# Laying out the first loads of a decoder step block by block in memory

## The chip, the cores and the metric

The kernel runs on the 8 cores of one Trainium2 chip. Each core has a matmul engine (TensorE, PE in the profile), a vector engine (VectorE, DVE), an activation engine (ScalarE, ACT), a general engine (GpSimd, POOL) and a queue engine (SyncE, SP) that here issues nearly all loads. Sixteen DMA engines per core move data between memory (HBM) and the on-chip memory SBUF with its 128 partitions. The metric is the device time of one execution in microseconds, taken on the slowest core.

## The reference

One layer of a hybrid decoder on a prompt of 512 tokens and 8 single-token samples, model width 1024, all in float32:

```
xn = rmsnorm(x, n_mix_pre)
q, fp, iv, og, lx, ly, ga, gb = split(xn @ w_in)            # w_in: 1024 x 8192
o     = hgrn2(silu(q), 1 - f, iv, log f)    with f from fp  # matrix state per head
out_a = (rmsnorm(o) * silu(og)) @ w_pa
h     = rglru(causal_conv(lx), gates wa, wx)                # linear recurrence
out_b = (gelu(ly) * h) @ w_pb
x     = x + rmsnorm((sigmoid(ga) * out_a + sigmoid(gb) * out_b) @ w_o)
gate, up = split(rmsnorm(x) @ w_fi)
x     = x + rmsnorm((silu(gate) * up) @ w_fo)
```

The outputs are x of both groups and the new recurrent states.

## The kernel before

Every core computes 64 of the 512 prompt rows as its own, with two sample rows, and for the recurrences it recomputes the projections of the rows before its own, in a window of 512 tokens. All large weights are cut by the host into 77 units of 128 partitions x 2048 float32 (1 MB, 8 KB per partition), in the order of use; one array `wts[77, 128, 2048]` holds them. The units 0 to 3 are the columns `iv` (values), 4 to 11 those of `lx` and `fp`, then come the other projections, the output weights and the feed-forward part.

Matmuls in full float32 precision are made from rounded parts: ScalarE writes the high part (`xgh` of x, `wh` of a unit, lines 491 and 468), VectorE or GpSimd subtracts it to get the low part (`xgl`, line 823; `wl`, line 295), and TensorE multiplies high x high, low x high and high x low (lines 1262 for the values, 1306, 1366).

x arrives transposed, as eight k-tiles `XT[:, k]` of 128 partitions (channels) x 512 tokens, 2 KB per partition. The order of the loads is written out by hand in the program of SP: first `prm` (small parameters), then in turn x0, piece 0 of unit 0, x1, piece 1, x2, piece 2, x3, piece 3, x4, x5, unit 1, x6, x7, unit 2, then x by token (`xtok`, 2 MB), the small `xo`, `ident`, `later` and `first`, unit 3, the gate weights `gw` and the masks. A piece of unit 0 is 512 of its 2048 columns (`FIRST_PIECES`), so it is one k-tile of the first unit. All these go through one queue, and each load has its own semaphore.

ScalarE takes them in a fixed order too: x0 (line 491), piece 0 (line 468), x1, piece 1, x2, piece 2, x3, piece 3, x4 to x7, then the two halves of unit 1. VectorE follows with the low parts in the same order. TensorE starts unit 0 as soon as x0 and piece 0 have their low parts, works through 4 k-tiles x 4 token tiles, and then needs unit 1 with x4 to x7. The semaphores `x_in{k}`, `first_in{k}` and `raw_in{place}` count the landings.

In host memory before the change, x is laid out as [128 partitions, 8 k-tiles, 512], so one k-tile is 128 rows of 2 KB, one every 16 KB. A piece of unit 0 is 128 rows of 2 KB, one every 8 KB. The units from 1 on are read whole, as one block of 1 MB each.

Of the kernel before, what the change touches and what calls it, by code (L numbers as in the profile page):

```python
# [28 lines left out]
P = 128  # L29
# [47 lines left out]
FIRST_PIECES = tuple((i * 512, (i + 1) * 512) for i in range(4))  # L77
# [38 lines left out]
def low_count(u):  # L116

    return 2 * (u // PARTS + 1) + (2 if u % PARTS == 0 else 0)
# [37 lines left out]
        self.wait()  # L156


def decoder(nc, wts, xt_in, xo_in, xtok_in, prm_in, gw_in, later_in, first_in, gains_in, ident_in, masks_in, shg_in,
            y_out, hg_p, hg_s, tail_out):  # L160
    with ExitStack() as ctx:
        def sb(name, shape, dt=F32):
            return ctx.enter_context(nc.sbuf_tensor(name, shape, dt))
# [3 lines left out]
        def E(name):  # L167
            if name not in sems:
                sems[name] = ctx.enter_context(nc.semaphore(name))
            return sems[name]  # L170

        raw = sb("raw", [P, RAWS, UNITW])
# [7 lines left out]
        xt = sb("xt", [P, 8 * W])  # L180
# [45 lines left out]
        XT = xt[:, 0:KT * SEQ].rearrange("p (k t) -> p k t", k=KT)  # L226
# [44 lines left out]
        def row_half(ap, hf):  # L271
            return ap[:, hf * 512:(hf + 1) * 512]
# [9 lines left out]
        def raw_unit(u):  # L282
            s = RAW_PLACES[u][0]
            if s < RAWS:
                return raw[:, s]
            if s in PLACE_LRU:
                return xt[:, 4 * W * PLACE_LRU.index(s):][:, 0:UNITW]
            return late[:, (4 if s == PLACE_WINDOW else 9) * D:][:, 0:UNITW]
# [8 lines left out]
        def used(eng, u):  # L297

            eng.wait_ge(E("unit_used"), u + 1)
# [48 lines left out]
        @block.sync  # L348
        def _(eng):
            def unit(u):  # L350

                place, before = RAW_PLACES[u]
                if before is not None:
                    eng.wait_ge(E(f"lo_ready{before % PARTS}"), low_count(before))
                elif place in PLACE_LRU:
                    eng.wait_ge(E("scan_done"), KT - 2 * (place == PLACE_LRU[0]))
                elif place == PLACE_WINDOW:
                    used(eng, U_Q - 1)
                elif place == PLACE_QUERIES:
                    eng.wait_ge(E("o_done"), 1)  # L360
                eng.dma_start(raw_unit(u), wts[u]).then_inc(E(f"raw_in{place}"), 16)

            eng.dma_start(prm[:], prm_in).then_inc(E("prm_in"), 16)
            for k in range(KT):
                eng.dma_start(XT[:, k], xt_in[:, k]).then_inc(E(f"x_in{k}"), 16)
                if k < len(FIRST_PIECES):
                    c0, c1 = FIRST_PIECES[k]
                    eng.dma_start(raw[:, 0, c0:c1], wts[0][:, c0:c1]).then_inc(E(f"first_in{k}"), 16)
                if k == 5:
                    unit(1)  # L370
            unit(2)
            eng.dma_start(XTOK[:], xtok_in).then_inc(E("xtok_in"), 16)
            eng.dma_start(XOWN, xo_in).then_inc(E("xown_in"), 16)
            eng.dma_start(ident[:], ident_in).then_inc(E("id_in"), 16)
            eng.dma_start(later[:], later_in).then_inc(E("later_in"), 16)
            eng.dma_start(first[:], first_in).then_inc(E("first_col_in"), 16)
            unit(3)
            eng.dma_start(gw[:], gw_in).then_inc(E("gw_in"), 16)
            eng.dma_start(KO[:, 0:MASKW // NH], masks_in).then_inc(E("masks_in"), 16)
            for u in range(4, NU):  # L380
                unit(u)
                if u == U_Q + 4:

                    eng.wait_ge(E("gates_done"), KT)
                    eng.dma_start(SS, shg_in).then_inc(E("ss_in"), 16)

            for hf in range(2):
                eng.wait_ge(E("y_ready"), hf + 1)
                eng.dma_start(y_out[:, hf * 512:(hf + 1) * 512], row_half(TB_, hf)).then_inc(E("y_out"), 16)
            eng.wait_ge(E("y_out"), 16 * 2)  # L390
# [408 lines left out]
        def _(eng):  # L799
# [3 lines left out]
            def low(u):  # L803

                if u >= NU:
                    return
                (_, c1), (c2, c3) = PIECES
                eng.wait_ge(E("hi_ready"), high_count(u, 0))
                o = make_low(eng, u, pool_cols(u), c1)
                if not pool_cols(u):  # L810
                    o.then_inc(E(f"lo_ready{u % PARTS}"), 1)
                eng.wait_ge(E("hi_ready"), high_count(u, 1))
                make_low(eng, u, c2, c3).then_inc(E(f"lo_ready{u % PARTS}"), 1)
# [783 lines left out]
def _channels(a):  # L1597

    a = np.asarray(a)
    return np.moveaxis(a.reshape(a.shape[:-1] + (KT, P)), (-1, -2), (0, 1))  # L1600
# [67 lines left out]
```

## Time and profile before

| what | before |
|---|---|
| device time, median of 3 runs | 410.25 us (410.23 to 411.1) |
| span of the profiled execution, slowest core (6) | 409.4 us |
| spans of the other cores | 401.9 to 409.2 us |
| TensorE busy in it | 377.1 us (92%) |
| VectorE, ScalarE, GpSimd busy | 332.6, 261.1, 86.2 us |
| bytes moved by DMA | 90.62 MB, mean 221 GB/s |

The span goes from the first to the last instruction on a core. The profile has no other time for that execution; the timed runs lie 0.83 to 1.7 us above the span. A wait is put down to the line that ended it. The clock that TensorE was granted is given as a share of full speed (2.4 GHz; 0.50 is the lower level of 1.2 GHz).

### The profile page before, as it was taken

What the parts mean: (1) busy time and instruction counts of PE and PEld (TensorE: products, weight loads), DVE (VectorE), ACT (ScalarE), POOL (GpSimd) and SP (SyncE); (2) the same over time, 40 slices, a digit from 0 to 9 for tenths busy, and PEclk for the clock granted to TensorE, in tenths of its full rate; (3) what the DMA queues carried; (4) which work ended last, traced back from release to release, by engine and by line L of the source; (5) the groups of instructions that cost most, each with busy time, mean ns of one, the idle gap of its engine ahead of it and who ended that gap; (6) DMA issues with size and microseconds to landing.
All of it is one profiled execution on the core that took longest, in us unless ns stands there. A gap on an engine that the chain in (4) does not pass through costs nothing. (4 is left out here: it accounts for less than half of the span.)

```text
span 409.4 us, 5069 instructions; the slowest of 8 cores (401.9 to 409.4 us)
## 1 busy us (share of the span) xinstructions
PE 377.1 (92%) x1804; PEld 263.3 (64%) x1804; DVE 332.6 (81%) x520; ACT 261.1 (64%) x360; POOL 86.2 (21%) x101
## 2 busy tenths in 40 slices
PE   0949999999999999998999899989969999999984
PEld 0838887888888888855656566655535555565552
DVE  1551943769979889799999987799978999998893
ACT  3457633375485485268876677667679877867781
POOL 0000920100101102023945723095600000000010
PEclk9988999999999999999999999999998999999998
DMA  7999382212203202288997644599999999999962
GB/s 140 271 329 326 118 283 86 90 55 104 103 2 103 104 10 93 104 237 299 299 317 251 240 150 159 195 324 316 345 327 338 332 343 352 335 348 335 344 243 100
DMA packets 14592, 90.62 MB, mean 221 GB/s; under 512 B 1933, under 2 KB 2317, under 8 KB 4261
## 3 DMA queue, kind: packets, MB, share of 16 engines
q1 hardware_dynamic: 14055, 87.87, 64.5%
q0 software_dynamic: 512, 2.43, 1.7%
q8 instruction: 14, 0.23, 0.2%
q14 instruction: 11, 0.09, 0.1%
HBM read 88.40 MB, written 1.89 MB: 221 GB/s over the span
## 5 line engine op out<-in xcount | busy, mean ns | idle before, releaser
L468 ACT ACTIVATE wh<-raw 128x1024 fp32r<-128x1024 f32 (+1 forms) x100 | 98.7, 1033 | 55.2 <-PE bank L1306 22.5
L295 DVE TENSOR_TENSOR wl<-raw,wh 128x1024 fp32r<-128x1024 f32 (+2 forms) x100 | 112.9, 1169 | 22.6 <-ACT wh L468 22.1
L1366 PE MATMUL bank<-wh,turned 128*66 128x512 f32 x272 | 86.4, 399 | 2.8 <-POOL wl L295 1.1
L1366 PEld LDWEIGHTS bank<-wh,turned 128*66 128x66 f32 x272 | 36.9, 138 | 28.8 <-issue 2.5
L1366 PE MATMUL bank<-wl,turned 128*66 128x512 f32 x136 | 54.1, 398 | 0.0
L1306 PE MATMUL bank<-xgh,wh 128*128 128x512 f32 x128 | 52.2, 408 | 0.0
L1306 PE MATMUL bank<-xgh,wl 128*128 128x512 f32 x128 | 49.9, 390 | 0.0
L1306 PE MATMUL bank<-xgl,wh 128*128 128x512 f32 x128 | 49.9, 390 | 0.0
L295 POOL TENSOR_TENSOR wl<-raw,wh 128x320 fp32r<-128x320 f32 x17 | 35.8, 2107 | 55.9 <-ACT wh L468 55.9
L295 DVE TENSOR_TENSOR wl<-xt,wh 128x1024 fp32r<-128x1024 f32 (+1 forms) x36 | 42.0, 1200 | 4.1 <-ACT wh L468 4.0
L468 ACT ACTIVATE wh<-xt 128x1024 fp32r<-128x1024 f32 x36 | 36.1, 1050 | 11.4 <-PE bank L1366 7.4
L1366 PE MATMUL bank<-wh,xoh 128*66 128x512 f32 x80 | 32.6, 407 | 2.0 <-DVE wl L295 2.0
L1366 PE MATMUL bank<-wh,xol 128*66 128x512 f32 x80 | 31.5, 394 | 0.0
L1366 PE MATMUL bank<-wl,xoh 128*66 128x512 f32 x80 | 31.5, 393 | 0.0
L1262 PE MATMUL bank<-wh,xgh 128*128 128x512 f32 x32 | 14.6, 458 | 15.5 <-DVE wl L295 15.5
L1306 PEld LDWEIGHTS bank<-xgh,wl 128*128 128x128 f32 x128 | 24.0, 188 | 5.1
L1306 PEld LDWEIGHTS bank<-xgl,wh 128*128 128x128 f32 x128 | 24.1, 188 | 5.0 <-issue 0.2
L1306 PEld LDWEIGHTS bank<-xgh,wh 128*128 128x128 f32 x128 | 24.0, 188 | 5.0 <-issue 0.2
L1366 PEld LDWEIGHTS bank<-wl,turned 128*66 128x66 f32 x136 | 18.8, 138 | 13.1 <-issue 0.4
L428 POOL COPY tail<-conv_mem 128x3 f32<-128x3 f32 x8 | 5.1, 644 | 100.2 <-DVE conv_mem L923 85.6
L295 DVE TENSOR_TENSOR wl<-late,wh 128x1024 fp32r<-128x1024 f32 (+1 forms) x20 | 23.2, 1190 | 2.1 <-ACT wh L468 2.0
L468 ACT ACTIVATE wh<-late 128x1024 fp32r<-128x1024 f32 x20 | 20.0, 1050 | 7.5 <-DMA late<-in_wts 3.8
(242 smaller groups left out, 665.2 us busy)
## 6 DMA issues: line engine op xcount, KB each, us to landing
raw<-in_wts SPq DMA_DIRECT2D x48, 1024.0 KB, 9.8
xt<-in_wts SPq DMA_DIRECT2D x18, 1024.0 KB, 12.1
late<-in_wts SPq DMA_DIRECT2D x10, 1024.0 KB, 10.9
xt<-in_xt SPq DMA_DIRECT2D x8, 256.0 KB, 9.5
V<-in_xtok SPq DMA_DIRECT2D x1, 2048.0 KB, 23.6
raw<-in_wts SPq DMA_DIRECT2D x4, 256.0 KB, 7.8
gw<-in_gw SPq DMA_DIRECT2D x1, 1024.0 KB, 23.5
gw<-in_shg SPq DMA_DIRECT2D x1, 1024.0 KB, 6.7
```

The lines of the kernel that those rows point to most:

```text
L295: return eng.tensor_tensor(wl[:, u % PARTS, c0:c1], raw_unit(u)[:, c0:c1], wh[:, u % PARTS, c0:c1].bitcast(F32), SUB)
L428: cp(tail[:, n, 3:6], xp[:, SEQ:SEQ + CW - 1])
L468: act(wh[:, u % PARTS, c0:c1], raw_unit(u)[:, c0:c1], AF.Copy).then_inc(E("hi_ready"), 1)
L1262: o = mm(banks[4 * hf + t], x[:, k, cols], w[:, kk * 512:(kk + 1) * 512], start=k == 0 and n == 0, stop=k == KT - 1 and n == 2)
L1306: o = mm(main_bank(i), w[:, cols], x[:, k], start=k == 0 and n == 0, stop=k == KT - 1 and n == 2)
L1366: o = mm(bank[0:M], x[:, k], w[:, kk * width:(kk + 1) * width], start=start and kk == 0 and n == 0, stop=stop and kk == 3 and n == 2)
```

## The change

The host writes x k-tile by k-tile, [8, 128, 512], so that `xt_in[k]` is one block of 256 KB. The first unit is taken out of `wts` and written piece by piece as an array of its own, `w0[4, 128, 512]`, so that `w0_in[k]` is one block of 256 KB as well. The remaining units stay as they were, in `wts[1:]`, and are read with the index `u - 1`. The tiles on chip, the order of the loads and the semaphores are the same, and the order of instructions on every engine is the same as before.

```
-def decoder(nc, wts, xt_in, xo_in, xtok_in, ...
+def decoder(nc, wts, w0_in, xt_in, xo_in, xtok_in, ...
...
-                eng.dma_start(raw_unit(u), wts[u]).then_inc(E(f"raw_in{place}"), 16)
+                eng.dma_start(raw_unit(u), wts[u - 1]).then_inc(E(f"raw_in{place}"), 16)
...
             for k in range(KT):
-                eng.dma_start(XT[:, k], xt_in[:, k]).then_inc(E(f"x_in{k}"), 16)
+                eng.dma_start(XT[:, k], xt_in[k]).then_inc(E(f"x_in{k}"), 16)
                 if k < len(FIRST_PIECES):
                     c0, c1 = FIRST_PIECES[k]
-                    eng.dma_start(raw[:, 0, c0:c1], wts[0][:, c0:c1]).then_inc(E(f"first_in{k}"), 16)
+                    eng.dma_start(raw[:, 0, c0:c1], w0_in[k]).then_inc(E(f"first_in{k}"), 16)
                 if k == 5:
                     unit(1)
...
+    first_unit = np.ascontiguousarray(wts[0].reshape(P, len(FIRST_PIECES), -1).transpose(1, 0, 2))
...
-            "wts": wts, "xt": np.ascontiguousarray(_channels(win)),
+            "wts": wts[1:], "w0": first_unit, "xt": np.ascontiguousarray(_channels(win).transpose(1, 0, 2)),
```

## Rows read from the trace of the kernel before

**Rows 1.** Page, busy time, share of the span and instructions of TensorE, core 6.

```profile
PE 377.1 (92%) x1804; PEld 263.3 (64%) x1804; DVE 332.6 (81%) x520; ACT 261.1 (64%) x360; POOL 86.2 (21%) x101
```

**Rows 2.** Spans and mean granted clock of cores.

```profile
core 0: 401.9 us, clock 0.993
core 1: 409.2 us, clock 0.986
...
core 3: 407.5 us, clock 0.985
core 4: 407.2 us, clock 0.983
...
core 6: 409.4 us, clock 0.983
```

**Rows 3.** Waits of TensorE on core 6: us in total, times, longest.

```profile
PE bank L1262 <- DVE wl L295: 15.5, 2, 10.3
```

**Rows 4.** Timeline of core 6, 0 to 30 us: start us, duration us, engine, line.

```profile
1.20 0.42 SPq L365 DMA_DIRECT2D xt<-in_xt  x1
...
4.02 0.72 ACT L491 ACTIVATE xgh<-xt,prm 128x512 fp32r<-128x512 f32 x1 [1.79 <-DMA xt<-in_xt]
...
8.89 0.63 ACT L468 ACTIVATE wh<-raw 128x512 fp32r<-128x512 f32 x1 [4.14 <-DMA raw<-in_wts]
...
10.29 0.80 PE L1262 MATMUL bank<-wh,xgh 128*128 128x512 f32 x1 [10.29 <-DVE wl L295]
...
14.47 0.63 ACT L468 ACTIVATE wh<-raw 128x512 fp32r<-128x512 f32 x1 [1.39 <-DMA raw<-in_wts]
...
23.37 1.33 ACT L491 ACTIVATE xgh<-xt,prm 128x512 fp32r<-128x512 f32 x2 [5.46 <-DMA xt<-in_xt]
...
28.10 0.79 PE L1262 MATMUL bank<-wh,xgh 128*128 128x512 f32 x1 [5.19 <-DVE wl L295]
```

**Rows 5.** Timeline of core 0, first matmul of unit 1.

```profile
23.93 0.50 PE L1262 MATMUL bank<-wh,xgh 128*128 128x512 f32 x1 [0.77 <-DVE wl L295]
```

**Rows 6.** Windows of cores 6, 1, 4: engines' busy us; last: PEclk, DMA share, GB/s.

```profile
core 6: us, PE busy (x) PEld busy (x) DVE busy (x) ACT busy (x) POOL busy (x), PEclk, DMA share, GB/s
2.00:8.00 6.00, 0.00 (x0) 0.00 (x0) 0.75 (x1) 0.94 (x3) 0.00 (x0) 1.00 0.85 116
8.00:14.00 6.00, 3.71 (x10) 2.98 (x11) 4.15 (x6) 3.95 (x6) 0.00 (x0) 1.00 0.93 281
28.00:34.00 6.00, 5.90 (x14) 4.64 (x15) 3.82 (x14) 2.67 (x4) 0.00 (x0) 0.51 1.01 280
34.00:40.00 6.00, 6.00 (x29) 4.93 (x28) 0.00 (x0) 5.86 (x11) 0.00 (x0) 1.00 1.01 381
...
core 1: us, PE busy (x) PEld busy (x) DVE busy (x) ACT busy (x) POOL busy (x), PEclk, DMA share, GB/s
2.00:8.00 6.00, 0.00 (x0) 0.00 (x0) 0.82 (x2) 1.57 (x4) 0.00 (x0) 1.00 0.88 174
8.00:14.00 6.00, 5.32 (x17) 4.26 (x18) 3.48 (x6) 3.50 (x6) 0.00 (x0) 1.00 0.98 257
34.00:40.00 6.00, 6.00 (x28) 4.96 (x27) 0.00 (x0) 5.86 (x10) 0.00 (x0) 1.00 1.02 376
...
core 4: us, PE busy (x) PEld busy (x) DVE busy (x) ACT busy (x) POOL busy (x), PEclk, DMA share, GB/s
2.00:8.00 6.00, 0.00 (x0) 0.00 (x0) 1.15 (x2) 1.69 (x5) 0.00 (x0) 1.00 0.90 223
8.00:14.00 6.00, 5.74 (x14) 4.50 (x15) 4.34 (x7) 4.07 (x7) 0.00 (x0) 1.00 1.02 283
34.00:40.00 6.00, 6.00 (x28) 4.98 (x27) 0.39 (x4) 5.88 (x12) 0.35 (x1) 1.00 0.94 339
```

**Rows 7.** Windows of core 6, two of the first in steps of 2 us.

```profile
6.00:8.00 2.00, 0.00 (x0) 0.00 (x0) 0.00 (x0) 0.00 (x0) 0.00 (x0) 1.00 1.02 119
...
10.00:12.00 2.00, 1.71 (x4) 1.43 (x5) 1.88 (x4) 1.90 (x4) 0.00 (x0) 1.00 1.00 361
```

More of the change, by code:

```diff
@@ L156, in then_wait, with decoder @@
         self.wait()
-def decoder(nc, wts, xt_in, xo_in, xtok_in, prm_in, gw_in, later_in, first_in, gains_in, ident_in, masks_in, shg_in,
+def decoder(nc, wts, w0_in, xt_in, xo_in, xtok_in, prm_in, gw_in, later_in, first_in, gains_in, ident_in, masks_in, shg_in,
             y_out, hg_p, hg_s, tail_out):
```

## Prediction
> **What bounds the kernel now.** I read the page's busy times first, then the spans of the cores, the waits of TensorE (PE), the timeline of the first 30 us, and last the windows of the DMA traffic. TensorE is busy for 92% of the span of the slowest core, core 6 [rows 1], so the time is its work plus its few waits. The time that counts is that of the slowest core, and the cores differ: 401.9 us on core 0 against 409.2 on core 1 and 409.4 on core 6 [rows 2]. They execute the same instructions, so the difference is waiting or clock. On core 6 the largest wait of TensorE is for the first weights, 15.5 us in two pieces, the longer 10.3 us [rows 3]. The two pieces are seen in the timeline [rows 4]: the first matmul starts at 10.29 us, after ScalarE had waited until 8.89 us for the first piece of weights, and the first matmul of unit 1 starts at 28.10 us after another 5.19 us of waiting. That second start comes 4.7 us after x6 (the load of k-tile 6 of x) released ScalarE at 23.37 us: ScalarE rounds x6 and x7, then the two halves of unit 1, and VectorE follows with the low parts, all in one chain. So two landings set the start-up: that of the first piece of unit 0, and that of x6, x7 and unit 1, which stand behind all twelve loads that the change touches.
>
> What a late start costs is seen by comparing cores. On core 0 the same matmul of unit 1 starts at 23.93 us after a wait of 0.77 us [rows 5], and its span ends 401.9 - 23.93 = 378.0 us later. On core 6 it is 409.4 - 28.10 = 381.3 us. The 3.3 us between them are nearly explained by the clock: from 28 to 34 us core 6 was granted 0.51 of full speed [rows 6], that is about the lower level of 1.2 GHz, after 5.19 us in which TensorE had idled; 6 us at about half speed lose 2.9 us. So every microsecond by which unit 1 starts earlier reaches the end of the span, and 2.9 us more may come back where the idle stretch gets short enough.
>
> **Why the loads are late.** The twelve loads are 256 KB each, eight of x and four of the first unit. SP issues x0 at 1.20 us in 0.42 us and goes on with the others behind it, while x0 itself is taken up by ScalarE only at 4.02 us [rows 4]; so from 2 us on the queue is not short of work. Yet between 2 and 8 us core 6 moves 116 GB/s with its DMA engines 0.85 busy, core 1 moves 174 and core 4 223; between 8 and 14 us the three move 281, 257 and 283; and between 34 and 40 us, when only contiguous 1 MB units and the like are loaded, 381, 376 and 339 [rows 6]. A busy engine that moves little is a packet that waits for memory. The bytes from 2 to 14 us (6 x (116 + 281) = 2382 KB on core 6) are just those of the first eight changed loads with prm (2.18 MB) and most of x4, so all of this traffic but prm reads 2 KB rows at a step of 16 KB (x) or 8 KB (unit 0).
>
> **The change part by part.** No instruction is added, removed or moved on any engine: the same twelve loads are issued in the same place by the same queue, with 128 rows of 2 KB each, into the same tiles. Only the addresses in memory differ: one block of 256 KB instead of 128 rows spread over 2 MB (x) or 1 MB (unit 0). I count the issue on SP at the same 0.42 us: 128 rows are described as before, and from the second load on the packets wait behind earlier bytes, not for an issue, so a dearer or cheaper one by some tenths would be covered by them. The units 1 and up keep their layout under a shifted index: zero. The other loads and all arithmetic stay: zero, with no cover needed.
>
> What is left is the pace of the twelve loads, which the trace of before does not show in the new layout. Bounds: at the low end the layout does not matter and the gain is nothing, since the same strided rows move at 361 GB/s between 10 and 12 us with the engines 1.00 busy, against 119 GB/s with 1.02 busy between 6 and 8 us [rows 7]; a step in memory alone doesn't forbid full pace. At the high end the twelve loads go at the pace of the contiguous units. Core 6 then moves its 2382 KB at 381 GB/s in 6.3 us instead of 12 and gains 5.7 us; core 1 moves 6 x (174 + 257) = 2586 KB at 376 GB/s in 6.9 us and gains 5.1; core 4 moves 6 x (223 + 283) = 3036 KB at 339 GB/s in 9.0 us and gains 3.0. The spans become 403.7, 404.1 and 404.2.
>
> The new loads share one property with each row: contiguous as the units are, short rows at the very start as the pieces are. So I take the pace halfway between a core's own mean from 2 to 14 us and its contiguous pace. Core 6: mean 198, halfway 290, 2382 KB in 8.2 us, gain 3.8, span 405.6. Core 1: mean 215, halfway 296, 8.7 us, gain 3.3, span 405.9. Core 4: mean 253, halfway 296, 10.3 us, gain 1.7, span 405.5. Core 3, at 407.5 the next of the others [rows 2], is below these with a gain of 1.6 or more. Core 1 decides: 405.9 us. The median of the runs shown, 410.25, lies 0.85 us above the profiled span of 409.4, and I add the same: **406.8 us**.
>
> I leave the clock's 2.9 us out of the sum: the first matmul comes earlier too, by about as much as unit 1 does, so the idle stretch of 5.19 us stays about as long. VectorE and ScalarE are not in the way of an earlier start: between the landings ScalarE waits 1.39 us before the work at 14.47 us and 5.46 us before x6 [rows 4]. What is late next is unit 1 itself, which lands behind x5 in the same queue and whose two halves ScalarE and VectorE must pass after x7.
>
> A rule speaks against the change. The Trainium skill (Perfetto Trace Analysis, "Contiguity and DMAs") says that for a DMA contiguity matters only along an SBUF partition's line; the rows stay 2 KB there before and after, so by that rule the sum is zero and the time 410.25. The row of 361 GB/s agrees with it, the rows from 2 to 8 us leave it open.
>
> **The rivals.** *No change.* The slow first 8 us belong to the start itself (every core and its neighbours begin at once, at 116 to 223 GB/s on these three cores), not to the addresses. For it: 361 GB/s on strided rows two microseconds after the slow stretch. Against it: the mean from 8 to 14 us, still mostly strided, stays 56 to 119 GB/s under the contiguous pace on all three cores. Time: 410.25, and 409.4 to 411.1 with a new draw of who waits for whom.
>
> *More than forecast.* The full contiguous pace gives 404.2 + 0.85 = 405.0; if unit 1 then follows unit 0 with a gap as on core 0 (0.77 us), the stretch at 0.51 goes too: 405.0 - 2.9 = 402.1.
>
> *Slower.* Sixteen DMA engines that read inside one block of 256 KB at a time stand closer together in memory than on rows spread over 1 or 2 MB, and could get in each other's way all through the twelve loads instead of for 6 us. For it: the stretch from 28 to 34 us, in which small blocks such as xo, ident and the masks are loaded, moves only 280 GB/s where the next moves 381 [rows 6]. Its price: if core 6 stayed at 116 GB/s until 14 us, 6 x (281 - 116) = 990 KB would be left over, 3.5 us at 281 GB/s, and unit 1 would start that much later: 409.4 + 3.5 + 0.85 = 413.8. It decides from the point at which the mean pace from 2 to 14 us falls below 198 GB/s; at the 280 of the small blocks it doesn't.
>
> **How the numbers follow.** Forecast, 405.0 to 409.3: 0.38. More than forecast, under 405.0: 0.14. No change, within 0.2% (0.8 us, about what a measurement of this kernel can tell from nothing): 0.26. Slower: 0.22. Faster is the sum of the first two, 0.52. The range for 8 in 10 goes from 402.0 (full pace with the clock back) to 412.5 (two thirds of the slower rival's price), which leaves out about 0.05 below and 0.12 above. The forecast's own range is 405.0 to 409.3.
>
> **What would show it.** Right: between 2 and 8 us the slow cores move well over 116 and 174 GB/s; the first piece of unit 0 releases ScalarE before 8.89 us on core 6; the first matmul of unit 1 stands near 24 to 25 us; the rest after it still takes 378 to 381 us. Wrong in its first step: the pace from 2 to 8 us stays at 116 to 223 GB/s. Wrong in its second: TensorE starts sooner, but x6 and unit 1 land when they did, and the wait before unit 1 grows by what the first wait lost. Wrong in its third: unit 1 starts sooner and the rest takes longer, for instance because the weights of the last part, not TensorE, set its pace.

## The result and the profile after

The changed kernel takes 406.25 us (median of 4 runs, 405.15 us the lowest and 414.24 the highest) against 410.51 us (410.23 to 411.1, also 4 runs) for the kernel before beside it. The ratio, without that highest run, is 0.9899, with a 95% interval of 0.9877 to 0.992. On another chip the same pair gave 0.9915 (0.9884 to 0.9947). On the two chips of the layout experiments below, cores 4 to 7 ran at a lower granted clock in every run, those of the kernel before too, so times are set only beside the kernel before on the same chip, and the reading there rests on cores 0 to 3.

The page of the changed kernel, core 2, the slowest, against [rows 1]; then the spans of cores, against [rows 2]:

```profile
PE 375.2 (93%) x1804; PEld 260.9 (64%) x1804; DVE 332.4 (82%) x520; ACT 260.7 (64%) x360; POOL 87.1 (22%) x101
```

```profile
core 0: 401.0 us, clock 0.993
core 1: 401.3 us, clock 0.987
core 2: 404.7 us, clock 0.994
core 3: 401.3 us, clock 0.989
core 4: 400.8 us, clock 0.987
...
core 6: 404.2 us, clock 0.991
```

In these two executions core 1 gave back 7.9 us, core 6 5.2, core 0 0.9. Which core is the slowest has changed, and the best one has hardly moved: the change lifts the cores that started late.

The windows of the first 20 us on cores 6, 1 and 4, with that from 28 to 34 us on core 6 (the last three columns are the granted clock, the share of the DMA engines and GB/s), against [rows 6]:

```profile
core 6: us, PE busy (x) PEld busy (x) DVE busy (x) ACT busy (x) POOL busy (x), PEclk, DMA share, GB/s
2.00:8.00 6.00, 0.00 (x0) 0.00 (x0) 1.27 (x2) 1.79 (x5) 0.00 (x0) 1.00 0.81 208
8.00:14.00 6.00, 5.78 (x18) 4.67 (x19) 4.43 (x8) 4.45 (x8) 0.00 (x0) 1.00 1.05 328
14.00:20.00 6.00, 6.00 (x28) 4.95 (x28) 2.49 (x4) 2.41 (x4) 0.00 (x0) 1.00 1.03 328
28.00:34.00 6.00, 6.00 (x29) 4.95 (x28) 0.00 (x0) 4.46 (x8) 0.00 (x0) 1.00 1.02 335
...
core 1: us, PE busy (x) PEld busy (x) DVE busy (x) ACT busy (x) POOL busy (x), PEclk, DMA share, GB/s
2.00:8.00 6.00, 0.38 (x1) 0.39 (x2) 1.44 (x2) 2.01 (x5) 0.00 (x0) 1.00 0.87 207
8.00:14.00 6.00, 6.00 (x19) 4.71 (x19) 4.79 (x7) 4.81 (x8) 0.00 (x0) 1.00 1.04 330
...
core 4: us, PE busy (x) PEld busy (x) DVE busy (x) ACT busy (x) POOL busy (x), PEclk, DMA share, GB/s
2.00:8.00 6.00, 0.63 (x2) 0.54 (x3) 1.44 (x2) 1.57 (x4) 0.00 (x0) 1.00 0.86 223
8.00:14.00 6.00, 6.00 (x21) 4.75 (x20) 4.59 (x7) 4.73 (x8) 0.00 (x0) 1.00 1.01 320
```

The three cores now load alike, where they moved 116, 174 and 223 GB/s in the first stretch before. From 2 to 8 us they stay slower than from 8 to 14 us (207 to 223 against 320 to 330 GB/s) in the new layout too: that part of the slow stretch is not the layout's, and its cause is not shown.

The timeline of core 6, first 23 us, against [rows 4]:

```profile
5.23 0.72 ACT L491 ACTIVATE xgh<-xt,prm 128x512 fp32r<-128x512 f32 x1 [3.00 <-DMA xt<-in_xt]
...
6.81 0.63 ACT L468 ACTIVATE wh<-raw 128x512 fp32r<-128x512 f32 x1 [0.86 <-DMA raw<-in_w]
...
8.22 0.80 PE L1262 MATMUL bank<-wh,xgh 128*128 128x512 f32 x1 [8.22 <-DVE wl L295]
...
17.99 1.34 ACT L491 ACTIVATE xgh<-xt,prm 128x512 fp32r<-128x512 f32 x2 [3.59 <-DMA xt<-in_xt]
...
22.73 0.50 PE L1262 MATMUL bank<-wh,xgh 128*128 128x512 f32 x1 [1.71 <-DVE wl L295]
```

The first piece of weights is there 2.1 us sooner and so is the first matmul; x6 is taken up 5.4 us sooner (17.99 against 23.37 us), and unit 1 starts 5.4 us sooner. The wait before it has shrunk from 5.19 to 1.71 us, and no stretch at half clock follows any more: from 28 to 34 us the granted clock is 1.00 where it was 0.51, and from 20 to 36 us it is 1.00 on all eight cores. On all eight cores unit 1 now starts between 22.11 and 22.93 us, where it was 23.93 to 28.10.

Not all of that arrived at the end. Core 6 should have won 5.4 us and 2.9 us of clock and won 5.2. Of the 3.1 us between, a new wait before unit 3 took 1.55 us and one at a later place 0.8 us; the rest was not traced. Core 2 shows the first of them. Its timeline at the first matmuls of unit 1 and of unit 3 (unit 3 adds to the banks `gra` and `gix`, which unit 2 began), and VectorE's work ahead of the latter:

```profile
22.11 0.50 PE L1262 MATMUL bank<-wh,xgh 128*128 128x512 f32 x1 [2.11 <-DVE wl L295]
...
36.31 0.18 DVE L864 RECIPROCAL rt<-rt 128x4 f32<-128x4 f32 x1 [9.80 <-ACT rr L482]
...
37.95 0.37 DVE L848 TENSOR_SCALAR sp<-sp 128x8 f32<-128x8 f32 x1
...
43.21 3.52 DVE L295 TENSOR_TENSOR wl<-raw,wh 128x1024 fp32r<-128x1024 f32 x3
...
45.65 0.50 PE L1262 MATMUL gra<-wh,xgh 128*128 128x512 f32 x1 [1.45 <-DVE wl L295]
```

VectorE waits 9.80 us for the row scales (ScalarE makes them from x by token, which it takes up at 28.60 us), then spends 5 us in short parameter instructions (from line 848 on), and only then makes the low part of unit 3. Before, TensorE came late enough on the slow cores 1 and 6 to have no wait here; now core 2 waits 1.45 us. And the last part holds waits too, those of TensorE on core 2 from 325 us on:

```profile
PE bank L1366 <- DVE wl L295: 1.3, 1, 1.3
PE bank L1522 <- DVE late L1166: 1.0, 1, 1.0
```

The first is for the low part of a weight unit. The second is for VectorE's row work, which stands in its order behind such low parts. From 325 us on ScalarE waits 10.7 us in all for units to land, and with half the bytes (below) these waits are gone: the weights come late.

### The profile page after: what moved, and what is told of

Same layout as the page of the kernel before. It is cut to its first block and busy times, and to the rows that moved or that the text cites. A ratio compares the mean times of both kernels' runs of the same rounds, so it can differ in the third digit from the quotient of the medians.

```text
span 404.7 us, 5069 instructions; the slowest of 8 cores (400.8 to 404.7 us)
## 1 busy us (share of the span) xinstructions
PE 375.2 (93%) x1804; PEld 260.9 (64%) x1804; DVE 332.4 (82%) x520; ACT 260.7 (64%) x360; POOL 87.1 (22%) x101
## 5 line engine op out<-in xcount | busy, mean ns | idle before, releaser
L1262 PE MATMUL bank<-wh,xgh 128*128 128x512 f32 x32 | 13.4, 417 | 9.6 <-DVE wl L295 9.6
```

The lines of the kernel that those rows point to most:

```text
L1262: o = mm(banks[4 * hf + t], x[:, k, cols], w[:, kk * 512:(kk + 1) * 512], start=k == 0 and n == 0, stop=k == KT - 1 and n == 2)
```

## The experiments

### Which part of the layout: x alone, unit 0 alone, padded rows, far rows

Each of these but the last was built and run on two chips. The edits here and below are shown without the ends of lines that do not change, and `...` stands for lines left out.

Only x by k-tile (against the changed kernel):

```
-  eng.dma_start(raw[:, 0, c0:c1], w0_in[k])
+  eng.dma_start(raw[:, 0, c0:c1], w0_in[:, c0:c1])
...
-  first_unit = np.ascontiguousarray(wts[0].reshape(P, len(FIRST_PIECES), -1).transpose(1, 0, 2))
+  first_unit = np.ascontiguousarray(wts[0])
```

> Only x is laid out by k-tile; the pieces of unit 0 are 2 KB rows at a step of 8 KB again. Both theories of the layout (steps of 8 and 16 KB set many engines on the same places of memory; or any reading in separate rows is slow) expect a part of the gain of 4.2 us: x is 8 of the 12 loads, so about two thirds, 407.5 us, with 2 to 8 us at 180 to 210 GB/s on the slow cores. If the start alone decided, it would be 410.3.

> x by k-tile alone, once more. From the first traces, where one of two loads of the first unit took 2 to 3 us on every core that could be read, unit 1 started at 23.2 to 25.0 us: a ratio of 0.993 to 0.997, half of the gain.

Only unit 0 by piece:

```
-  eng.dma_start(XT[:, k], xt_in[k])
+  eng.dma_start(XT[:, k], xt_in[:, k])
...
-  "xt": np.ascontiguousarray(_channels(win).transpose(1, 0, 2)),
+  "xt": np.ascontiguousarray(_channels(win)),
```

> Only unit 0 is laid out by piece; x is read in 2 KB rows at a step of 16 KB again. Theory of the layout: a third of the gain or less, 409 us, since 4 of 12 loads change. Rival, that the first piece of unit 0 alone was the slow load: nearly the whole gain, 406.5 us.

> The first unit by piece alone, once more. From the first traces, where one load of 256 KB still took 1.6 to 2.5 us on every core that could be read and unit 1 started at 23.6 to 25.9 us with the clock at half on three of four: a ratio of 0.993 to 0.998, no more than x alone. If one side carried the whole gain, its kernel would show 0.990 and the other 1.000.

Padded, rows of 2 KB at steps of 18 KB and 10 KB:

```
-  eng.dma_start(XT[:, k], xt_in[k])
+  eng.dma_start(XT[:, k], xt_in[:, k * SEQ:(k + 1) * SEQ])
...
-  eng.dma_start(raw[:, 0, c0:c1], w0_in[k])
+  eng.dma_start(raw[:, 0, c0:c1], w0_in[:, c0:c1])
...
-  first_unit = np.ascontiguousarray(wts[0].reshape(P, len(FIRST_PIECES), -1).transpose(1, 0, 2))
+  first_unit = np.pad(wts[0], ((0, 0), (0, 2560 - UNITW)))
...
-  "xt": np.ascontiguousarray(_channels(win).transpose(1, 0, 2)),
+  "xt": np.pad(_channels(win).reshape(P, KT * SEQ), ((0, 0), (0, 4608 - KT * SEQ))),
```

> Neither x nor unit 0 is contiguous by load; both stay in rows of 2 KB, but the rows stand at steps of 18 KB (x) and 10 KB (unit 0) instead of 16 and 8 KB. Theory A, the power-of-two step is what makes engines collide: as the changed kernel, 406.3 us, 2 to 8 us at 207 to 231 GB/s on all cores. Theory B, one contiguous block is what counts: as before, 410.3 us, with cores at 116 to 223 GB/s.

> The padded kernel once more (rows of 2 KB at steps of 18 and 10 KB), on a chip whose two halves run alike. Theory A, the power-of-two step: 0.9% to 1.1% under the kernel before, like the changed kernel (ratio 0.9899 to 0.9915), unit 1 at 22 to 23.5 us on all cores. Theory B, one block per load: a ratio of 0.997 to 1.000.

Far, the same edit with rows of 16384 floats (64 KB) in both arrays:

```
...
+  first_unit = np.pad(wts[0], ((0, 0), (0, 16384 - UNITW)))
...
+  "xt": np.pad(_channels(win).reshape(P, KT * SEQ), ((0, 0), (0, 16384 - KT * SEQ))),
```

> Rows of 2 KB at a step of 64 KB for both x and unit 0, in arrays of their own. Theory A: worse than before, the same collisions or more on a larger power of two, 411 to 416 us, 2 to 8 us at 80 to 170 GB/s. Theory B: as before, 410 to 411 us. Rival, that separate arrays or shifted addresses made the gain and not the layout: 406.3 us.

What was measured, with the start-up read on cores 0 to 3 (on all eight for the changed kernel and the kernel before). "Longest wait" is, core by core, the longest that ScalarE waits for one load from piece 0 to x5. The last column is the mean span of cores 0 to 3 over all runs, less that of the kernel before beside it, with a 95% interval. The second start of the kernel before is that of a run below which differs from it only in the feed-forward loads.

| kernel | GB/s, 2 to 8 us | longest wait, us | start of unit 1, us | median, against the kernel before beside it | cores 0 to 3, us |
|---|---|---|---|---|---|
| before | 116 to 223; again 126 to 182 | 1.6 to 4.1; again 1.7 to 3.8 | 23.93 to 28.10; again 23.12 to 27.55 | | |
| changed | 207 to 231; again 198 to 231 | 0.6 to 1.6; again 0.5 to 1.6 | 22.11 to 22.93; again 21.93 to 23.15 | 406.25, 410.51; again 409.29, 411.88 | |
| x alone | 130 to 165; again 117 to 180 | 2.0 to 3.0; again 1.9 to 4.8 | 23.25 to 25.00; again 22.73 to 25.27 | 427.09, 430.08; again 426.64, 429.33 | -0.6 ± 0.9; again -0.9 ± 1.1 |
| unit 0 alone | 171 to 240; again 167 to 238 | 1.1 to 2.8; again 1.2 to 2.2 | 23.58 to 25.89; again 22.82 to 25.62 | 426.98, 430.08; again 428.45, 429.33 | -1.1 ± 0.8; again -1.9 ± 1.2 |
| padded | 210 to 228; again 216 to 229 | 0.8 to 1.0; again 0.6 to 1.1 | 22.38 to 23.51; again 22.56 to 22.88 | 425.3, 430.08; again 425.42, 429.33 | -1.9 ± 0.7; again -2.3 ± 1.1 |
| far | 169 to 201 | 0.9 to 1.3 | 23.74 to 24.27 | 425.86, 430.08 | -0.5 ± 0.8 |

The windows of core 0 and its first matmul of unit 1, padded; then the windows with x alone:

```profile
2.00:8.00 6.00, 0.39 (x1) 0.39 (x2) 1.35 (x2) 1.99 (x5) 0.00 (x0) 1.00 0.92 215
8.00:14.00 6.00, 6.00 (x20) 4.75 (x20) 4.49 (x7) 4.54 (x8) 0.00 (x0) 1.00 0.99 315
```

```profile
23.42 0.50 PE L1262 MATMUL bank<-wh,xgh 128*128 128x512 f32 x1 [2.81 <-DVE wl L295]
```

```profile
2.00:8.00 6.00, 0.00 (x0) 0.00 (x0) 0.75 (x1) 0.95 (x3) 0.00 (x0) 1.00 0.88 130
8.00:14.00 6.00, 3.91 (x11) 3.16 (x12) 3.80 (x6) 4.46 (x7) 0.00 (x0) 1.00 1.04 377
```

The padded kernel starts like the changed one, and no load of it is one block. So reading one contiguous block is not what helps; the step of 8 and 16 KB between the rows is what hurt, and 2 KB of padding does as well as the new layout. Both sides carry a part. The waits show it most plainly: with x alone, the longest is for a piece of unit 0, at its step of 8 KB, in all eight readings; with unit 0 alone it is for a k-tile of x, at its step of 16 KB, in all eight. It is mostly one load, among the first four after x0, that keeps ScalarE waiting for 1 to 5 us and holds up the fixed order behind it. With x alone the first stretch stays at 117 to 180 GB/s, lower than my expectation of 180 to 210; with unit 0 alone the rate is better at first, but three of four cores in the first run start unit 1 later than 24.8 us. Neither half reaches the changed kernel's 22.93 us on all cores.

The far kernel is a miss for the theory as I had put it: a larger power of two should have been worse than before and is better, 169 to 201 GB/s, between the two. On the spans of cores 0 to 3 its gain cannot be told from nothing. Its arrays stand apart as in the changed kernel, and it doesn't reach that kernel's start; with x alone unit 0 has an array of its own too, at the old step, and its pieces stay slow. So separate arrays alone are not the cause either. Why a step of 64 KB costs less than 8 and 16 KB is open. So is the share of each half in microseconds: by the medians unit 0 alone gave 3.1 us the first time and 0.9 the second, and the intervals of both halves overlap.

### Where the rest of the gain went

The changed kernel again, on a third chip, beside the kernels that follow:

> The changed kernel once more, beside the kernel before on this chip, as the reference for the others of this call. Start-up as in its first trace: all cores move 205 to 235 GB/s from 2 to 8 us, unit 1 starts at 22 to 23 us, a wait of 0.5 to 2 us at about 45 us before unit 3, and 1 to 3 us of waits of TensorE after 285 us on the slower cores. Time 1% under the kernel before.

409.29 us against 411.88, ratio 0.9915 (0.9884 to 0.9947); unit 1 starts at 21.93 to 23.15 us on the eight cores, with the wait before unit 3 as in the first trace but larger on the slowest core, 5 (407.3 us), and with the clock lost behind it. Its first matmuls of unit 3:

```profile
47.32 0.50 PE L1262 MATMUL gra<-wh,xgh 128*128 128x512 f32 x1 [2.65 <-DVE wl L295]
...
48.22 0.63 PE L1262 MATMUL gra<-wh,xgh 128*128 128x512 f32 x1
48.64 0.63 PE L1262 MATMUL gra<-wh,xgl 128*128 128x512 f32 x1
```

From 48.2 to 50 us the granted clock of this core is 0.50, and a matmul takes 0.63 us instead of 0.39: the new wait of 2.65 us brought back, in small, the loss that the change had taken away at 28 us.

Parameter work first on VectorE:

```
-            spread()
-            softplus()
+            softplus()
+            spread()
```

> The changed kernel with one more edit: VectorE does its small parameter work (softplus, about 6 us of short instructions) while it waits for x by token, not behind that wait, so that the low part of unit 3 is ready 5 us sooner. Theory, that a part of the start-up's gain was given back in a new wait before unit 3: that wait (0.6 to 2.0 us) is gone and the time is 0.5 to 1.5 us under the changed kernel. Rival, that the weights of the last 120 us set the end on the slow cores: the wait is gone, but the same time returns after 285 us, and the total stays within 0.3 us.

VectorE of core 0 in this kernel, from the parameter work to the low part of unit 3:

```profile
26.79 0.17 DVE L848 TENSOR_SCALAR sp<-sp 128x8 f32<-128x8 f32 x1
...
30.14 0.17 DVE L859 TENSOR_SCALAR prm<-prm 128x16 f32<-128x16 f32 x1
...
36.05 0.18 DVE L864 RECIPROCAL rt<-rt 128x4 f32<-128x4 f32 x1 [5.74 <-ACT rr L482]
...
37.16 2.35 DVE L295 TENSOR_TENSOR wl<-raw,wh 128x1024 fp32r<-128x1024 f32 x2
```

The parameter work lies in what was idle time, the low part of unit 3 is ready at 39.5 us, and no core shows a wait of TensorE from 30 to 60 us. The time is 406.41 us, ratio 0.9854 (0.9822 to 0.9885) to the kernel before, against 0.9915 for the changed kernel on the same chip. By the ratios that is 2.5 us (2.9 between the medians of all runs), above the 0.5 to 1.5 expected. The two intervals just touch, but the slowest of the four runs, 406.62 us, is under the fastest of the changed kernel there, 407.59. The wait of 2.65 us on the slowest core and the clock behind it (granted 0.57 from 48 to 52 us, an estimate of 1.7 us lost) are enough for that. The theory of the new wait stands; the rival, that the time returns later and the total stays within 0.3 us, does not. This version beats both kernels.

Half the bytes in the last part, by half the partitions (the other 64 keep older weights), on the changed kernel and, with `wts[u]`, on the kernel before:

```
-  eng.dma_start(raw_unit(u), wts[u - 1])
+  n = P // 2 if u >= U_FFN else P
+  eng.dma_start(raw_unit(u)[0:n], wts[u - 1][0:n])
```

> The changed kernel, but each of the 33 feed-forward units is loaded for 64 of its 128 partitions only (the rest of the tile keeps older weights), so the last 120 us ask for half the bytes. Theory, that late weights hold back the slow cores: all cores end 378 to 380 us after the start of unit 1, the slowest span is 402 or less, 2 to 3 us under the changed kernel. Rival, that the loss after 285 us is not the weights': no change within 0.5 us.

> The kernel before with the same halved feed-forward loads. Theory: its late start leaves the last part less pressed, so it gains at most 1 us, and the step from this kernel to the halved changed kernel is 6 to 8 us, as much as the start-up alone gained, against 4.3 between the full kernels. Rival: the step between the halved kernels is 4.3 us too.

Both came out slower than expected: 411.48 and 415.97 us, beside 411.88 for the kernel before. The edit did not do what it was for. Loads of 64 partitions keep the DMA engines almost as busy as full ones, and the last full unit ahead of them in the queue comes late: from 285 to 295 us core 7 (halved changed kernel) moves 159 to 167 GB/s with its DMA engines 1.00 to 1.01 busy. ScalarE waits 3.1 to 5.2 us for that unit on the eight cores, where the changed kernel has 1.5 at most, and TensorE of core 7 waits 4.06 us at 299 us, where from 50 us on core 2 of the changed kernel waits at most 1.3 us for a unit:

```profile
299.25 1.12 PE L1367 MATMUL bank<-wh,turned 128*66 128x512 f32 x2 [4.06 <-DVE wl L295]
```

The step between the two is 4.5 us; between the full kernels it was 4.3 on the first chip and 2.6 on this one. Since a loss of another kind was put in, that decides nothing. What can be read is the last part: from 325 us on that core has no wait of TensorE at all, and none of ScalarE for a landing.

Half the bytes by half the columns, on all partitions, from an array of their own (the other columns keep older weights):

```
-  eng.dma_start(raw_unit(u), wts[u - 1])
+  dst, src = (raw_unit(u)[:, 0:D], wf_in[u - U_FFN]) if u >= U_FFN else (raw_unit(u), wts[u - 1])
+  eng.dma_start(dst, src)
+  "wf": np.ascontiguousarray(wts[U_FFN:, :, 0:D])
```

> The changed kernel with each of the 33 feed-forward units loaded for half of its columns only, from an array of their own, on all 128 partitions (the other half keeps older weights): half the bytes in the last 120 us without the slow 64-partition form. Theory, late weights hold back the slow cores: TensorE's clock aside, no core loses more than 0.5 us against another after 310 us, the slowest span is 400 to 403, the time 1.5 to 3 us under the changed kernel on the same chip (ratio 0.983 to 0.987). Rival, the late loss has another cause: the ratio stays at 0.990 to 0.9915.

The windows from 330 to 370 us: first the changed kernel (core 2), then half the partitions (core 7), then half the columns (core 0):

```profile
330.00:370.00 40.00, 40.00 (x181) 23.84 (x180) 36.71 (x43) 29.37 (x38) 0.00 (x0) 1.00 1.00 339
```

```profile
330.00:370.00 40.00, 40.00 (x182) 23.89 (x181) 38.20 (x44) 30.51 (x38) 0.00 (x0) 1.00 0.82 188
```

```profile
330.00:370.00 40.00, 40.00 (x181) 23.84 (x180) 37.74 (x44) 31.29 (x40) 0.00 (x0) 1.00 0.56 189
```

Now the engines are 0.56 busy, and on cores 0 to 3 TensorE has no wait and ScalarE none for a landing from 325 us on: from the same matmul (the 1501st, at 325 to 334 us) to the end of the span these four take 73.56 to 73.59 us (the halved partitions gave 73.55 to 73.61 on all sixteen cores), where the eight cores of the changed kernel take 73.60 to 76.88 and those of the kernel before 74.00 to 76.55. So late weights do cost the slow cores up to 3.3 us, and they did so before the change: it is an old loss, not one that the change brought. The median was 420.23 us, against 429.33 for the kernel before and 425.42 for the padded kernel on that chip. The mean span of cores 0 to 3 fell by 5.2 ± 1.0 us against the kernel before (ten of its eleven runs; in the other these cores took over 442 us), that of the padded kernel by 2.3 ± 1.1; the changed kernel itself was not run there, so the size is an indication only.

## Why the prediction came out as it did, point by point

**What bounds the start.** Right. The landings of the first piece and of x6, x7 and unit 1 set the start-up, and both came earlier.

**The pace, halfway between strided and contiguous.** Forecast 290 GB/s on core 6 and 296 on cores 1 and 4 from 2 to 14 us; measured (208 + 328) / 2 = 268, (207 + 330) / 2 = 268 and (223 + 320) / 2 = 272. The term was too large by about a tenth, because from 2 to 8 us the new layout too reaches only 207 to 231 GB/s. The high end, the full contiguous pace of 339 to 381, was not reached. With the measured pace my own sum would have given gains of 3.1, 2.4 and 0.8 us; unit 1 gained 5.4, 3.4 and 2.9 us on cores 6, 1 and 4, where 3.8, 3.3 and 1.7 were forecast. So a mean pace was the wrong measure of when a load lands, and the gain on core 1 came out near the forecast only because the pace was set too high. On core 4, from the start to the point at which ScalarE took up x6, 5.5 MB moved before (266 GB/s over 20.62 us) and 4.6 MB after (258 over 17.74), where the loads up to x6 make 4.0 MB: before, bytes of later loads had moved while one of these was still out. What the change took away is the one load that came late, more than a low mean pace.

**The clock left out.** This step failed. I wrote that the first matmul comes earlier "by about as much as unit 1 does", so that the idle stretch stays. It came 2.1 us earlier on core 6 and unit 1 5.4 us; the wait fell to 1.71 us, and to 2.18 us or less on every core, and the stretch at half clock is gone everywhere. That is up to 2.9 us more, which I had given to the rival "more than forecast". My condition for it, a gap as short as core 0's 0.77 us, was too narrow: the clock stayed at 1.00 behind waits of 0.94 to 2.18 us.

**What follows unit 1 takes as long as before.** This step failed as well, and the other way. I had 378 to 381 us; core 2 takes 404.7 - 22.11 = 382.6. The wait before unit 3 (1.45 us there, 2.65 us with a stretch at half clock on the slowest core of the third chip) took the place of part of the wait removed, which the run with the parameter work first shows; and core 2 lost 3.3 us to late weights against the halved loads.

**The sum.** 405.9 us for the slowest span, 404.7 measured; 406.8 us for the time, 406.25 measured. The nearness owes something to luck: the two misses above, of 2 to 3 us each, cancel, and the 0.85 us that I added from span to time came out as 1.8 in the profiled execution (406.5 us over a span of 404.7).

**The rivals.** No change is excluded by the ratio and its interval. The rule of the Trainium skill (Perfetto Trace Analysis, "Contiguity and DMAs"), by which contiguity matters only along a partition's line, gave 410.25: the measurement went 4.0 us under it, though the padded kernel agrees with it in so far as one block was not needed. Slower by a compact block: not seen, the compact loads move 312 to 330 GB/s from 8 to 14 us on the eight cores.

The mechanism that I gave ("contiguous as the units are") was a wrong reading of a right row: what the rows of 8 and 16 KB steps suffer from is their step. That the packets wait for memory, as I wrote, no run shows apart from any other place on the way. The Trainium skill (DMA: Bandwidth & Descriptors, "Latency and other measured facts") tells that copies between memory tensors lose rate at row pitches of 2 MiB and more and get it back by a padding of a few KiB. Here, on loads into SBUF, a padding of 2 KB gave the start back as well, but the loss was at steps of 8 and 16 KB, and the step of 64 KB hurt less than they do.

## What to carry to other kernels

When several cores run the same program and differ by some per cent, compare the start of one late instruction on each: here one row per core showed that 4.2 of the 7.5 us between cores 0 and 6 were made in the first 28 us, and the clock behind that wait made 2.9 more. (On core 1 only 2.4 of 7.3 us were made by then; late weights made 2.6 and the clock most of the rest.) Loads of 2 KB rows at steps of 8 and 16 KB were worth a padding or a new layout here, where nothing hides them; try it on such loads. When a stall at the start is removed, look at once for what the next unit now waits for; here 5 us of small work in the wrong place on VectorE were worth 2.5 us.

## What the hardware showed that I had not expected

Halving a load by its partitions is not halving its cost: 512 KB on 64 partitions move 188 GB/s with the DMA engines 0.82 busy, 512 KB on 128 partitions 189 GB/s with 0.56. And cores whose start-ups differ by up to 4.2 us under one layout (unit 1 at 23.93 to 28.10 us) come within 0.8 us of each other under another, with the same bytes, rows and order.
